# Tile 0's raw queries and keys read out by ScalarE, VectorE's set-up behind the first x scalings, and tile 0's last x ahead of the new tokens' x

## The chip, the cores and the metric

One Trainium2 chip, all 8 of its cores. Every core runs the same program on its own two prompt streams and two running streams; nothing is passed between cores. The time is the device time of the slowest core in microseconds (us), and a kernel's time is the median over its runs. In the rows the engines are PE (TensorE's matrix multiplications), PEld (its weight loads), DVE (VectorE), ACT (ScalarE), POOL (GpSimd) and SP (SyncE, which only issues transfers). L1630 is line 1630 of the kernel before.

## The reference, cut to what matters

One layer of a streaming encoder. Each input row x is RMS-normalised and projected into 13 pieces. Some of them feed an mLSTM branch (mq, mk, mv, mo, mz, two gates), some an attention branch (aq, ak, av, az), some the gates of the merge (gm, ga). What the change touches is the start of the layer and the normalisation of the attention's queries and keys:

```
h = rms_norm(x, norm_g)                       # x * rsqrt(mean(x*x) + EPS) * g
z = einsum("btd,de->bte", h, w_in) + b_in     # split into mq, mk, mv, mo, mz, mi, mf, aq, ak, av, az, gm, ga
q = rms_norm(aq.reshape(B, T, A_HEADS, A_HEAD_DIM), q_g)
k = rms_norm(ak.reshape(B, T, A_HEADS, A_HEAD_DIM), k_g)
```

A core has 2 prompt streams of 2048 rows and 2 x 16 new rows of running streams, each row 1024 wide.

## The kernel before, in words

The prompt rows are worked off in tiles of 512 rows, tile 0 to tile 7, each in four pieces of 128 rows. The 2 x 16 new rows are a ninth tile, called SM, whose groups run right behind tile 0's with the same weights. Weights come as 256 KB chunks into a ring of twelve places. Their first use reads them as float32 through GpSimd's queue (L1852), which makes bfloat16 of them; SyncE writes most of them back as bfloat16 (L2004), and later tiles read that copy.

All engines follow one written order, `ORDER`, that `plan()` makes before the program is built. A step has a kind, a tile and a piece: `xa` (mean square and reciprocal root of a piece of x), `xc` (x scaled), `xb` (eight transposes on TensorE and their readout into `hT`), `fm` (a group of eight 128x512 matmuls, channels on the partitions), `tm` (the same with rows on the partitions), `fv`, `ft`, `fu` (what follows on a group), `gt`, `ge`, `sc`, `gc` (the gates' scan) and so on. Each step has a place on a line of group numbers, moved by the table `SHIFT`; every engine goes through `ORDER` and issues its share of each step, in that order. Semaphores join the engines; a wait stops everything behind it on the same engine.

At the start ScalarE issues the transfers of `cpack` (biases, conv weights and such) and of `ident_f` (a float32 identity); both count on one semaphore, `l_const`. GpSimd issues the identity in bfloat16 (`identb`, L1841), which the transposes need. SyncE issues the x pieces. VectorE begins with two memsets, waits for all of `l_const`, and does the set-up: seven small instructions on `cpack` (L1475 to L1484). Then come the steps of `ORDER`: for tile 0 they are xc 0, xc 1, xb 0, xb 1, xc 2, xc 3, xc SM, xb 2, xb SM, xb 3. The first projection group, mq.0, waits for the readout of xb 3 (`d_hT`).

A group of aq or ak is read out like this. ScalarE squares it from its PSUM bank into `qsq` (L1361). VectorE copies it with its bias added into one of two buffers `QR` (step `fv`, L1630), which frees the bank. TensorE sums the squares per head (L1081), ScalarE makes the reciprocal root in `rstd` with a Ln and an Exp (step `ft`, L1418 and L1421), and VectorE multiplies the two (step `fu`, L1680 for queries, L1693 for keys), which frees `QR` and `rstd`. The groups mz and az use the two `QR` buffers as well, there filled by ScalarE (L1382, L1385).

Of the kernel before, what the change touches and what calls it, by code (L numbers as in the profile page):

```python
# [10 lines left out]
ALU = mybir.AluOpType  # L11
# [236 lines left out]
def with_stores(order, LN, loads, first):  # L248
# [268 lines left out]
    ("xb", 0, 3): 0.4,  # L517
# [36 lines left out]
def plan():  # L554
# [3 lines left out]
    for i in range(NP):  # L558
# [133 lines left out]
class Tally:  # L692
# [58 lines left out]
def build_pass(first):  # L751
# [30 lines left out]
    with st:  # L782
# [83 lines left out]
        def v3(ap, a):  # L866
            return ap.rearrange("p (a b) -> p a b", a=a)
# [67 lines left out]
        def bank(s, n=0):  # L935
            return pB[BANK[(s, n)]]
# [4 lines left out]
        def room(s, n=0):  # L941
            return f"B{BANK[(s, n)]}", (s, n)
# [86 lines left out]
        def tensor_program(pe):  # L1029
            W = Waits(pe)  # L1030
            for C.pos, s in enumerate(ORDER):
# [222 lines left out]
        def scalar_program(act):  # L1254
            W = Waits(act)
            for dst, src in [(cpack, cpack_d), (ident_f, ident_d)]:
                act.dma_start(out=dst[:], in_=src).then_inc(*tick("l_const", dst.name, 16))
            W.wait_ge(*at("o_half", 0))
            act.activation(out=rho[:, 0:4], in_=mhalf[:, 0:4], func=AF.Ln, scale=-1.0).then_inc(*tick("a_first", 0))
            for C.pos, s in enumerate(ORDER):  # L1260
# [73 lines left out]
                elif kind == "fm":  # L1334
# [52 lines left out]
                    else:  # L1387
# [82 lines left out]
        def vector_program(dve):  # L1470
# [3 lines left out]
            W.wait_ge(*C.total("l_const"))  # L1474
            dve.tensor_copy(out=v3(Gexs[:, :], 2)[:, :, 0:1], in_=stm.unsqueeze(2))  # L1475
            dve.tensor_scalar(out=bfm_h[:], in0=bfm, scalar1=0.5, scalar2=None, op0=ALU.mult)
            dve.tensor_scalar(out=relc, in0=relc, scalar1=-1.0, scalar2=None, op0=ALU.mult)
            dve.tensor_tensor(out=bmz[:], in0=bfm[:, BIAS_CH["mz"]:BIAS_CH["mz"] + 4], in1=mg, op=ALU.mult)
            dve.tensor_scalar(out=cw, in0=cw, scalar1=0.5, scalar2=None, op0=ALU.mult).then_inc(*tick("d_set", "cw"))
            W.wait_ge(*at("d_set", "cw"))  # L1480
            dve.tensor_tensor(out=cwb[:].unsqueeze(2), in0=bfm[:, 0:8].unsqueeze(2), in1=v3(cw, 8)[:, :, 3:4], op=ALU.mult) \
                .then_inc(*tick("d_set", "cwb"))
            W.wait_ge(*at("d_set", "cwb"))
            dve.scalar_tensor_tensor(out=cwb[:], in0=cb, scalar=0.5, in1=cwb[:], op0=ALU.mult, op1=ALU.add) \  # L1484
                .then_inc(*tick("d_set", "small"))
            for C.pos, s in enumerate(ORDER):
# [22 lines left out]
                elif kind == "xb":  # L1509
                    j, n, c0 = s[2], xrows(t), T.subs[s[2]]["c0"]  # L1510
                    W.wait_ge(*C.total("l_const"))
# [16 lines left out]
                elif kind == "sc":  # L1528
# [30 lines left out]
                    else:  # L1559
                        W.wait_ge(*at("a_dec", (t, gi)))  # L1560
# [62 lines left out]
                elif kind == "fv" and s[2] in ("aq", "ak"):  # L1623
                    f = ("fm",) + key
                    ch = BIAS_CH[s[2]] + s[3]
                    W.wait_ge(*at("a_sq", key))
# [32 lines left out]
                elif kind == "fu" and sm:  # L1659
                    W.wait_ge(*at("a_rstd", key)); W.wait_ge(*at("d_qr", key)); W.wait_ge(*at("d_set", "zeros"))  # L1660
# [537 lines left out]
```

## Time and profile before

| | before |
|---|---|
| time, median of 3 runs | 1235.32 us (1233.44 to 1236.38) |
| the profiled execution's own time | 1233.1 us |
| its span, slowest core (core 1) | 1231.6 us |
| spans of the eight cores | 1226.6 to 1231.6 us |
| busy: PE, DVE, ACT, POOL | 96%, 70%, 61%, 27% |
| DMA | 222.91 MB, mean 181 GB/s |

The page counts an engine's busy time over the whole span of the slowest core. The first tenth of the span differs from the rest: in slices of 30.8 us the PE row of the page reads 4789999..., so only there TensorE is short of work for a longer time. Trace times count from the first instruction of the core that is shown.

### The profile page before, as it was taken

To read this page: it belongs to the slowest core of one execution; us is meant where nothing else is said; L and a number is where in the kernel's file an instruction comes from. 1 tells how busy PE (TensorE), PEld (TensorE's weight loads), DVE (VectorE), ACT (ScalarE), POOL (GpSimd) and SP (SyncE) were. 2 spreads that over 40 slices of the span, in tenths; PEclk is the share of its full clock that TensorE was granted. 3 is DMA by queue.
4 is the path that set the end of the run, shared out by engine and by line. 5 is a ranking of instruction groups with operands and counts; after the bars stand their busy time and mean duration, and the time that the engine had idled before them with its cause. 6 is when DMAs were issued, how large, how long until landed. Compare 5 with 4: busy or idle time off the path is not lost.

```text
span 1231.6 us, 29206 instructions; the slowest of 8 cores (1226.6 to 1231.6 us)
## 1 busy us (share of the span) xinstructions
PE 1180.6 (96%) x8674; PEld 599.5 (49%) x8674; DVE 865.1 (70%) x1687; ACT 753.1 (61%) x1561; POOL 327.1 (27%) x556
## 2 busy tenths in 40 slices
PE   4789999999999999999999999999999999999998
PEld 2344555454444554445544454445544455445553
DVE  4778878546885679836897478846797468875535
ACT  4766866646666576566665475666656667667430
POOL 4224432443211322123221222123221222131313
PEclk9988999999999999999999999999999999999999
DMA  9996996997756557574645656465654646466473
GB/s 189 199 227 141 212 192 156 195 268 187 223 164 182 161 154 217 159 227 140 196 155 172 205 146 212 132 191 156 187 174 150 181 130 212 148 217 197 138 233 117
DMA packets 117639, 222.91 MB, mean 181 GB/s; under 512 B 13984, under 2 KB 15792, under 8 KB 117232
## 3 DMA queue, kind: packets, MB, share of 16 engines
q1 hardware_dynamic: 102000, 192.98, 51.1%
q0 software_dynamic: 14736, 26.80, 14.1%
q8 instruction: 76, 1.25, 0.4%
q10 hardware_dynamic: 752, 1.27, 0.4%
q14 instruction: 75, 0.61, 0.2%
HBM read 205.47 MB, written 40.17 MB: 199 GB/s over the span
## 4 chain that ended last, share of the span: by engine, by line
PE 75%; DVE 13%; issue 6%; ACT 3%; DMA 1%; DVEq 1%; POOL 0%; POOLq 0%; SPq 0%; ACTq 0%
PE ps_B L1060 40%; PE ps_B L1236 9%; PE ps_B L1070 8%; PE ps_B L1248 6%; DVE sb_CA L1611 5%; PE ps_B L1161 3%; PE ps_B L1177 2%; DVE sb_qkT L1621 2%; PE ps_B L1043 1%; PE ps_B L1081 1%; DMA sb_scr<-x_p 1%; PE ps_B L1119 1%; DVEq L746 1%; PE ps_B L1224 1%; DVE sb_ybuf L1834 1%
## 5 line engine op out<-in xcount | busy, mean ns | idle before, releaser
L1060 PE MATMUL ps_B<-sb_hT,sb_ring 128*128 128x512 bf16 x2816 | 662.8, 383 | 2.7 <-DVE sb_hT L1522 1.5
L1060 PEld LDWEIGHTS ps_B<-sb_hT,sb_ring 128*128 128x128 bf16 x2816 | 265.0, 99 | 303.2 <-issue 16.4
L1454 ACT ACTIVATE sb_PT<-ps_B 128x512 bf16<-128x512 f32 x280 | 149.4, 601 | 63.5 <-PE ps_B L1161 59.0
L1611 DVE SCALAR_TENSOR_TENSOR sb_CA<-sb_zr,sb_cpack,sb_CA 128x512 f32<-128x512 bf16 x192 | 149.8, 780 | 21.6 <-POOL sb_zr L1882 6.3
L1970 POOL TENSOR_TENSOR sb_mixT<-sb_scr 128x512 bf16<-128x512 f32 x60 | 77.6, 1293 | 228.2 <-DVE sb_scr L1827 199.0
L1394 ACT ACTIVATE sb_thg<-ps_B,sb_bfm_h 128x512 bf16<-128x512 f32 x120 | 82.5, 694 | 67.0 <-PE ps_B L1060 64.2
L1070 PE MATMUL ps_B<-sb_ring,sb_hT 128*128 128x512 bf16 x512 | 121.6, 381 | 1.2 <-DVE sb_hT L1522 1.1
L1248 PE MATMUL ps_B<-sb_ring,sb_mixT 128*128 128x512 bf16 x512 | 120.0, 379 | 1.9 <-POOL sb_mixT L1970 0.9
L1827 DVE SCALAR_TENSOR_TENSOR sb_scr<-sb_thg,ps_B 128x512 f32<-128x512 bf16 x116 | 76.4, 683 | 37.0 <-PE ps_B L1236 33.9
L1936 POOL TENSOR_TENSOR sb_rho<-sb_wcol,sb_mhalf 128x4 f32<-128x4 f32 (+1 forms) x34 | 41.4, 1217 | 208.4 <-DVE sb_wcol L1746 189.0
L1361 ACT ACTIVATE sb_qsq<-ps_B,sb_cpack 128x512 bf16<-128x512 f32 x64 | 43.8, 685 | 62.6 <-PE ps_B L1060 62.4
L1347 ACT ACTIVATE sb_zr<-ps_B,sb_cpack 128x512 bf16<-128x512 f32 x64 | 44.5, 695 | 56.9 <-PE ps_B L1060 37.5
L1783 DVE TENSOR_TENSOR sb_PT<-sb_PT,sb_EBM 128x512 bf16<-128x512 bf16 (+1 forms) x128 | 65.4, 553 | 15.1 <-ACT sb_PT L1454 15.0
L1248 PEld LDWEIGHTS ps_B<-sb_ring,sb_mixT 128*128 128x128 bf16 x512 | 48.2, 98 | 55.4 <-issue 3.3
L1070 PEld LDWEIGHTS ps_B<-sb_ring,sb_hT 128*128 128x128 bf16 x512 | 48.4, 98 | 54.1 <-issue 2.9
L1852 POOL DMA_DIRECT2D sb_ring<-w_all x84 | 48.1, 579 | 71.0 <-PE ps_B L1060 42.1
L1236 PE MATMUL ps_B<-sb_haT,sb_ring 128*128 128x512 bf16 x256 | 65.7, 379 | 0.0
L1377 ACT ACTIVATE sb_TH<-ps_B,sb_bfm_h 128x512 bf16<-128x512 f32 x64 | 44.3, 692 | 31.3 <-PE ps_B L1060 30.7
L1418 ACT ACTIVATE sb_rstd<-ps_B 128x512 f32<-128x512 f32 x64 | 37.9, 593 | 40.3 <-PE ps_B L1081 26.8
L1834 DVE SCALAR_TENSOR_TENSOR sb_ybuf<-ps_B,sb_ybuf 128x512 f32<-128x512 f32 (+1 forms) x58 | 39.8, 686 | 29.3 <-PE ps_B L1248 25.2
L1236 PE MATMUL ps_B<-sb_hmT,sb_ring 128*128 128x512 bf16 x224 | 57.5, 379 | 0.0
L1161 PE MATMUL ps_B<-sb_aqT,sb_KTr 64*128 64x128 bf16 x1120 | 50.9, 219 | 0.8 <-DVE sb_KTr L1693 0.8
(262 smaller groups left out, 1747.0 us busy)
## 6 DMA issues: line engine op xcount, KB each, us to landing
sb_ring<-wscr SPq DMA_DIRECT2D x460, 256.0 KB, 3.8
sb_ring<-w_all POOLq DMA_DIRECT2D x84, 256.0 KB, 10.5
wscr<-sb_ring SPq DMA_DIRECT2D x68, 256.0 KB, 7.7
sb_xin<-x_p SPq DMA_DIRECT2D x30, 512.0 KB, 5.0
sb_ybuf<-x_p SPq DMA_DIRECT2D x56, 256.0 KB, 4.0
y_p<-sb_ybuf SPq DMA_DIRECT2D x56, 256.0 KB, 2.9
v_p<-sb_stage SPq DMA_DIRECT2D x8, 256.0 KB, 2.9
k_p<-sb_KTr POOLq DMA_DIRECT2D x2, 1024.0 KB, 5.9
```

The costliest lines, as they stand in the source:

```text
L1060: i = pe.matmul(tokens(bank(s)[:, 0:NT], t), lhsT=wv[:, kc, :], rhs=hT_of(t, kc), start=(kc == 0), stop=(kc == 7))
L1070: i = pe.matmul(bank(s)[:, :], lhsT=hTs[:, 64 * kc:64 * kc + 128] if sm else hTv[p][:, kc, c0:c0 + n], rhs=v3(chunk(q), 2)[:, kc % 2, :], ...
L1161: i = pe.matmul(bank(s, 2 * pair + hh)[:, i4 * 128:(i4 + 1) * 128], lhsT=KTv[r, slot, c4, kt * 128:(kt + 1) * 128], rhs=aqTv[r, c4, c0:c0 ...
L1236: i = pe.matmul(bank(s, m)[:, 0:NT], lhsT=wbp[:, m, cc, :], rhs=src[:, cc, 0:NT], start=(cc == 0), stop=(cc == 3))
L1248: i = pe.matmul(bank(s)[0:n, :], lhsT=mixv[sm][:, dc, c0:c0 + n], rhs=v3(chunk(q), 2)[:, dc % 2, :], start=(dc == 0), stop=(dc == 7))
L1394: act.activation(out=thgv[gates_of(t, hf)][:, toff, 0:NT], in_=pb[:, 0:NT], func=AF.Tanh, bias=bfm_h[:, ch:ch + 1], scale=0.5).then_inc(*t ...
L1454: act.activation(out=PT[:, o:o + 512], in_=bank(s, n)[:, :], func=AF.Exp, scale=0.125) \
L1611: dve.scalar_tensor_tensor(out=acc, in0=zr[z][:, jt:jt + 512], scalar=cw[:, ch * 4 + jt:ch * 4 + jt + 1], in1=acc, op0=ALU.mult, op1=ALU.a ...
L1783: i = dve.tensor_tensor(out=PTv(nk)[:, hh, hs, lo:hi, :], in0=PTv(nk)[:, hh, hs, lo:hi, :], in1=EBMv[:, hh, hs, e0:e0 + hi - lo, :], op=AL ...
L1827: dve.scalar_tensor_tensor(out=scrv[halves(t, d4)][:, m, 0:NT], in0=thgv[gates_of(t, hf)][:, 4 * m + d4, 0:NT], scalar=1.0, in1=bank(s, m) ...
L1834: dve.scalar_tensor_tensor(out=yroom(y)[0:n, :], in0=bank(s)[0:n, :], scalar=0.25, in1=yroom(y)[0:n, :], op0=ALU.mult, op1=ALU.add).then_i ...
L1970: pool.tensor_tensor(out=mixv[sm][:, dc, 0:NT], in0=scrv[halves(t, s[3])][:, 0, 0:NT], in1=scrv[halves(t, s[3])][:, 1, 0:NT], op=ALU.add) \
```

## The change

Three things, and what they need:

- The step `fv` of aq and ak of tile 0 (eight groups) goes from VectorE to ScalarE: an activation with the function Identity and the group's bias, at the same place of `ORDER`. It counts on a new semaphore `a_qr`, frees the bank, and now ScalarE waits for the `QR` buffer. Tiles 1 to 7 and SM stay on VectorE.
- VectorE's set-up stands in its step xb 0 of tile 0, so behind the scalings xc 0 and xc 1. It waits for `cpack` alone: `ident_f` has a semaphore of its own, `l_ident`, for which the two later users of `ident_f` wait.
- The steps of tile 0's x run as xc 0, xc 1, xb 0, xb 1, xc 2, xc 3, xb 2, xb 3, xc SM, xb SM.

```diff
-    ("xb", 0, 3): 0.4,
...
             light += [(-3.2, (k, t, j)) for k, t, j in (("xc", 0, 0), ("xc", 0, 1), ("xb", 0, 0), ("xb", 0, 1), ("xc", 0, 2), ("xc", 0, 3),
-                                                        ("xc", SM, 0), ("xb", 0, 2), ("xb", 0, 3), ("xb", SM, 0))]
+                                                        ("xb", 0, 2), ("xb", 0, 3), ("xc", SM, 0), ("xb", SM, 0))]
...
-            for dst, src in [(cpack, cpack_d), (ident_f, ident_d)]:
-                act.dma_start(out=dst[:], in_=src).then_inc(*tick("l_const", dst.name, 16))
+            for dst, src, sem in [(cpack, cpack_d, "l_const"), (ident_f, ident_d, "l_ident")]:
+                act.dma_start(out=dst[:], in_=src).then_inc(*tick(sem, 0, 16))
...
+                elif kind == "fv" and t == 0 and s[2] in ("aq", "ak"):
+                    ch = BIAS_CH[s[2]] + s[3]
+                    for e in turn(f"QR{QRN[key] % 2}", key):
+                        W.wait_ge(*e)
+                    act.activation(out=QR[QRN[key] % 2][:, 0:NT], in_=bank(("fm",) + key)[:, 0:NT], func=AF.Identity,
+                                   bias=bfm[:, ch:ch + 1], scale=1.0).then_inc(*tick("a_qr", key, ends=[room(("fm",) + key)]))
...
                 elif kind == "xb":
                     j, n, c0 = s[2], xrows(t), T.subs[s[2]]["c0"]
-                    W.wait_ge(*C.total("l_const"))
+                    if (t, j) == (0, 0):
+                        W.wait_ge(*C.total("l_const"))
+                        (the seven instructions of the set-up, unchanged)
...
                 elif kind == "fv" and s[2] in ("aq", "ak"):
+                    if t == 0:
+                        continue
...
-                    W.wait_ge(*at("a_rstd", key)); W.wait_ge(*at("d_qr", key)); W.wait_ge(*at("d_set", "zeros"))
+                    W.wait_ge(*at("a_rstd", key)); W.wait_ge(*at("a_qr" if t == 0 else "d_qr", key)); W.wait_ge(*at("d_set", "zeros"))
```

## Rows read from the trace of the kernel before

**Rows 1.** The page, section 1: busy time, share of the span, instructions.
```profile
PE 1180.6 (96%) x8674; PEld 599.5 (49%) x8674; DVE 865.1 (70%) x1687; ACT 753.1 (61%) x1561; POOL 327.1 (27%) x556
```

**Rows 2.** All cores: span, mean granted TensorE clock (1 is full speed).
```profile
core 1: 1231.6 us, clock 0.989
...
core 5: 1231.5 us, clock 0.994
```

**Rows 3.** Stages of core 1: length, busy PE PEld DVE ACT POOL, clock, DMA share, GB/s.
```profile
86.00:109.00 23.00, 19.61 (x136) 9.38 (x134) 18.51 (x36) 17.50 (x54) 9.03 (x13) 0.97 0.99 220
109.00:140.00 31.00, 29.79 (x228) 15.49 (x228) 23.79 (x55) 24.32 (x60) 13.55 (x26) 0.89 0.70 132
```

**Rows 4.** PE's waits, core 1: us in total, times, longest.
```profile
PE ps_B L1091 <- DVE sb_decd L1563: 10.9, 2, 9.6
```

**Rows 5.** Timeline, core 1, 0 to 24 us: start, length, engine, line, [idle before <-releaser].
```profile
9.31 0.15 DVE L1475 COPY sb_Gexs<-sb_cpack 4x2 f32<-4x2 f32 x1 [7.24 <-DMA sb_ident_f<-ident]
...
10.28 1.42 DVE L1507 TENSOR_SCALAR sb_PT<-sb_xin,sb_rsx 128x1024 bf16<-128x1024 f32 x2
...
11.18 1.86 PE L1043 MATMUL ps_B<-sb_identb,sb_PT 128*128 128x128 bf16 x16 [11.18 <-DVE sb_PT L1507]
...
14.57 0.20 ACT L1308 ACTIVATE sb_rsx<-sb_rsx 128x1 f32<-128x1 f32 x1
14.57 0.74 DVE L1507 TENSOR_SCALAR sb_PT<-sb_scr,sb_rsx 128x1024 bf16<-128x1024 f32 x1
...
17.39 1.34 PE L1043 MATMUL ps_B<-sb_identb,sb_PT 32*128 32x32 bf16 x16 [0.92 <-DVE sb_PT L1507]
...
18.83 1.23 DVE L1522 TENSOR_TENSOR sb_hT<-ps_B,sb_cpack 128x1024 bf16<-128x1024 bf16 x1
...
20.20 3.57 PE L1060 MATMUL ps_B<-sb_hT,sb_ring 128*128 128x512 bf16 x8 [1.48 <-DVE sb_hT L1522]
```

**Rows 6.** DMA issues, core 1, 0 to 30 us: KB, us from issue to landing.
```profile
sb_identb<-ident POOLq DMA_DIRECT2D x1, 32.0 KB, 8.6
```

**Rows 7.** The same, core 5, 0 to 20 us.
```profile
sb_identb<-ident POOLq DMA_DIRECT2D x1, 32.0 KB, 10.5
```

**Rows 8.** Timeline, core 5, PE, 12 to 38 us.
```profile
12.35 1.87 PE L1043 MATMUL ps_B<-sb_identb,sb_PT 128*128 128x128 bf16 x16 [12.35 <-DVE sb_PT L1507]
...
36.76 1.46 PE L1060 MATMUL ps_B<-sb_hT,sb_ring 128*128 128x512 bf16 x6 [1.69 <-DMA sb_ring<-w_all]
```

**Rows 9.** Timeline, core 1, SP and PE, 31 to 38.5 us.
```profile
34.20 0.32 SPq L2004 DMA_DIRECT2D wscr<-sb_ring  x1
...
34.48 1.89 PE L1060 MATMUL ps_B<-sb_hT,sb_ring 128*128 128x512 bf16 x8
```

**Rows 10.** Groups by form, core 1: count, busy us, mean ns, idle before.
```profile
L1630 DVE TENSOR_SCALAR sb_QR<-ps_B,sb_cpack 128x512 bf16<-128x512 f32 x64 | 47.3, 742 | 0.5 <-ACT sb_qsq L1361 0.3
...
L1385 ACT ACTIVATE sb_QR<-ps_B,sb_cpack 128x512 bf16<-128x512 f32 x32 | 21.8, 682 | 0.0
```

**Rows 11.** Timeline, core 1, 80 to 125 us.
```profile
80.66 0.61 PE L1043 MATMUL ps_B<-sb_identb,sb_xs 128*128 128x128 bf16 x8 [0.73 <-DVE sb_xs L1507]
...
83.09 0.69 ACT L1361 ACTIVATE sb_qsq<-ps_B,sb_cpack 128x512 bf16<-128x512 f32 x1 [1.19 <-PE ps_B L1060]
...
103.54 1.91 DVE L1507 TENSOR_SCALAR sb_xs<-sb_xin,sb_rsx 128x1024 bf16<-128x1024 f32 x1
103.83 1.06 POOL L1916 TENSOR_TENSOR sb_ybuf<-sb_ybuf,sb_gcols 128x516 f32<-128x516 f32 x1
...
107.49 0.21 PE L1119 MATMUL ps_B<-sb_vu,sb_SW 16*16 16x129 bf16 x1 [1.18 <-DVE sb_SW L1729]
...
121.43 1.28 ACT L1377 ACT_TABLE_LOAD   x1 [0.75 <-PE ps_B L1060]
...
124.14 0.38 PE L1108 MATMUL ps_B<-sb_identb,sb_qkT 128*128 128x128 bf16 x4 [1.21 <-ACT sb_QR L1385]
```

**Rows 12.** A stage of core 5; columns as in rows 3.
```profile
109.00:140.00 31.00, 29.95 (x265) 16.62 (x265) 26.33 (x61) 26.17 (x63) 15.82 (x30) 1.00 0.84 165
```

More of the change, by code:

```diff
@@ L1085, in tensor_program @@
                     gi, L = g["gi"], T.subs[g["subs"][0]]["n"]
-                    W.wait_ge(*at("a_R3", key)); W.wait_ge(*at("a_R1e", key)); W.wait_ge(*at("d_decd", key)); W.wait_ge(*at("o_set", "ones"))
+                    W.wait_ge(*at("a_R3", key)); W.wait_ge(*at("a_R1e", key)); W.wait_ge(*at("d_decd", key)); W.wait_ge(*at("o_set", "ones")); W.wait_ge(*C.total("l_ident"))
                     for e in turn(*room(s)):
@@ L1473, in vector_program @@
             dve.memset(aqs, 0.0).then_inc(*tick("d_set", "zeros"))
-            W.wait_ge(*C.total("l_const"))
[L1475 to L1485, printed above, removed]
             for C.pos, s in enumerate(ORDER):
@@ L1510, in vector_program @@
                     j, n, c0 = s[2], xrows(t), T.subs[s[2]]["c0"]
-                    W.wait_ge(*C.total("l_const"))
+                    if (t, j) == (0, 0):
+                        W.wait_ge(*C.total("l_const"))
+                        dve.tensor_copy(out=v3(Gexs[:, :], 2)[:, :, 0:1], in_=stm.unsqueeze(2))
+                        dve.tensor_scalar(out=bfm_h[:], in0=bfm, scalar1=0.5, scalar2=None, op0=ALU.mult)
+                        dve.tensor_scalar(out=relc, in0=relc, scalar1=-1.0, scalar2=None, op0=ALU.mult)
+                        dve.tensor_tensor(out=bmz[:], in0=bfm[:, BIAS_CH["mz"]:BIAS_CH["mz"] + 4], in1=mg, op=ALU.mult)
+                        dve.tensor_scalar(out=cw, in0=cw, scalar1=0.5, scalar2=None, op0=ALU.mult).then_inc(*tick("d_set", "cw"))
+                        W.wait_ge(*at("d_set", "cw"))
+                        dve.tensor_tensor(out=cwb[:].unsqueeze(2), in0=bfm[:, 0:8].unsqueeze(2), in1=v3(cw, 8)[:, :, 3:4], op=ALU.mult) \
+                            .then_inc(*tick("d_set", "cwb"))
+                        W.wait_ge(*at("d_set", "cwb"))
+                        dve.scalar_tensor_tensor(out=cwb[:], in0=cb, scalar=0.5, in1=cwb[:], op0=ALU.mult, op1=ALU.add) \
+                            .then_inc(*tick("d_set", "small"))
                     W.wait_ge(*at("p_x", key))
@@ L1559, in vector_program @@
                     else:
-                        W.wait_ge(*at("a_dec", (t, gi)))
+                        W.wait_ge(*at("a_dec", (t, gi))); W.wait_ge(*C.total("l_ident"))
                         if t in range(1, NP):
@@ L1673, in vector_program @@
                     qr = QRN[key] % 2
-                    W.wait_ge(*at("a_rstd", key)); W.wait_ge(*at("d_qr", key)); W.wait_ge(*at("d_set", "zeros"))
+                    W.wait_ge(*at("a_rstd", key)); W.wait_ge(*at("a_qr" if t == 0 else "d_qr", key)); W.wait_ge(*at("d_set", "zeros"))
                     done = [("rstd", key), (f"QR{qr}", key)]
```

## The prediction

> **What bounds the kernel now.** I read the page first: TensorE is busy for 1180.6 of 1231.6 us [rows 1], so the time is TensorE's work plus about 51 us in which it has none. A change that touches tile 0 alone can only shorten some of those 51 us, or lengthen them. PE's waits put the largest ones ahead of 125 us: the transposes' first start, 11.18 us [rows 5]; 10.9 us until the gates' scan is through on VectorE [rows 4]; then a row of short ones, of 0.73, 1.18 and 1.21 us [rows 11]. Behind 160 us TensorE is fed nearly all the time, so I take it that an offset won or lost by then stays to the end of that core. The time is that of the slowest core, and the two slowest stand level: core 1 with 1231.6 and core 5 with 1231.5 us [rows 2]. They are late for different reasons, so both are worked through below. Core 1 runs a stretch behind 109 us partly at the lower clock (granted clock 0.89, that is a part of it at 1.2 GHz), core 5 runs the same stretch at 2.4 GHz throughout [rows 3, 12].
>
> **The set-up behind the scalings.** On core 1 the set-up begins at 9.31 us, when the float32 identity has landed, and the two scalings start behind it at 10.28: it costs 0.97 us of VectorE [rows 5]. Moved behind them, it costs the same 0.97, but in a place where VectorE waited for the transposes. What is late next is the bfloat16 identity. It was issued at 1.6 us and took 8.6 us, so it is there at 10.2 [rows 6]; on core 5 it took 10.5, so it is there at 12.1, and the transposes started 0.25 later, at 12.35 [rows 7, 8]. With the same 0.25 core 1 can start at 10.45 in place of 11.18: 0.73 us won. Core 5 wins nothing, since it was waiting for that transfer already. The set-up must be done when the first transposes are. The two scalings end at 11.70 now; without the set-up ahead of them they end by 10.73, and the set-up by 11.70, at the latest. The first eight transposes end near 11.4 to 11.5, so at worst 0.2 to 0.3 us of the set-up stand uncovered; I count none.
>
> **x 3 ahead of the new tokens.** From the third scaling's start (14.57) to the first projection matmul (20.20) it takes 5.63 us now [rows 5]. After: scaling to transposes 0.90 (as 10.28 to 11.18), one block of transposes and the hand-over 1.05 (an estimate from 16 in 1.86), two readouts of 1.2, the SM scaling of 0.74, and then, still ahead of mq.0 in TensorE's queue, SM's transposes: a hand-over of 0.15 and about 0.3 (16 took 1.34, eight long ones 0.93 of it). The sum is 5.55. So this part gives 0.1 us only: mq.0 no longer waits for SM's readout, but it now stands behind SM's scaling and transposes. The fourth root on ScalarE ends at 14.77, the fourth scaling then at 15.5, just ahead of its transposes (15.7): covered.
>
> The head then gives core 1 0.73 + 0.1 = 0.8 us, core 5 0.1 us. Further on, mz.0 needs a weight chunk that GpSimd issues at a fixed time behind its own memsets. SyncE's store of it (34.20) shows its landing on core 1, 0.28 ahead of the matmuls [rows 9]; with TensorE 0.8 earlier they would wait 0.7 us for it. Core 5 waits 1.69 us there [rows 8] and still stands, at the gates' scan, where core 1 stands when both are counted from mq.0: that wait is hidden behind the scan, which VectorE and ScalarE set. Bounds of the head: 0 (the chunk's landing decides) to 0.95 us; I take 0.8 and 0.1.
>
> **The raw readouts.** Eight instructions of 742 ns leave VectorE, eight of 682 ns reach ScalarE [rows 10]. Engines overlap the end of one with the next; neighbours start about 0.66 and 0.58 us apart, so VectorE is relieved of 5.3 us and ScalarE takes on 4.6. Neither is on the path in full. No table load is added: such a readout of az stands between others without one of its own [rows 10]. By stretches, on core 1:
> - To 83 us (aq.0, aq.1). VectorE is behind here: x of tile 1 is scaled 0.66 earlier, so TensorE's wait of 0.73 ahead of its transposes and ScalarE's next input (83.09, idle 1.19 before) come 0.6 earlier [rows 11]. ScalarE has aq.1's readout ahead of aq.0's root, which sends VectorE's product 0.3 later. Net at ScalarE, with aq.2's readout: about 0.3 won.
> - 83 to 109 us (aq.2, aq.3, ak.0, ak.1). ScalarE is busy 17.5 of 23 us, VectorE 18.5 [rows 3]. Two readouts stand in ScalarE's unbroken stretch, +1.2, against three less on VectorE ahead of the scaling at 103.54. That one takes 1.91 us in place of 0.74 beside GpSimd's multiply at 103.83 [rows 11]; 0.8 earlier it would be through before it. The matmuls at 107.49 waited 1.18 us for VectorE; then GpSimd's own operand is late next, 0.3 earlier than before, so the gain here ends at 0.85 us.
> - 109 to 124 us (ak.2, ak.3). TensorE bounds this one; ScalarE gets +1.2 ahead of the table load at 121.43, where it was idle for 0.75. So 0.4 of the 0.85 is lost again, and the start at 124.14, which waited for ScalarE, is 0.45 earlier.
>
> Added waits: ScalarE waits for a `QR` buffer, behind it stand the Ln and Exp of the same groups; the buffer of the group two before is free in each case by the rows, since its product precedes on VectorE by more than the root needs. Bounds of this part: all eight on ScalarE's path and nothing returned, 4.6 us slower; all three PE waits named (0.73, 1.18, 1.21) gone, 3.1 us faster. I take 0.45, near the rows at 121.43 and 124.14.
>
> That scaling has a rule in the Trainium skill. The 1.91 us beside a multiply of GpSimd is what the row shows [rows 11]. By the Trainium skill (SBUF — State Buffer, "Who interferes with whom") VectorE and GpSimd share a port pair that one of them holds for a whole instruction, and whoever issues second is blocked. By that rule the trace agrees, and the gain turns on which of the two comes first.
>
> On ScalarE's price the row shows 682 ns [rows 10]. The Trainium skill (ScalarE: Activation LUTs, "What ACT_TABLE_LOAD costs") gives about 280 ns + 0.833 ns per element for an activation with a bias per partition, an estimate of 706 ns here, less 93 overlapped; the sum would be 4.9 in place of 4.6 us.
>
> **The sum.** Core 1: 0.8 + 0.45 = 1.25 us, so 1230.35. Core 5: 0.1 + 0.45 = 0.55, so 1230.95, and it is the slowest now. The slowest span falls from 1231.6 to about 1230.9: 0.7 us faster, 0.06%. Against the profiled execution's own 1233.1 that is 1232.4. The median of the runs shown is 1235.3, 2.2 us above that execution, so the predicted time is 1235.3 - 0.7 = 1234.6, in round numbers. What this kernel's measurement can tell from no change is about 0.2%, 2.5 us: my forecast lies inside.
>
> **The rivals.**
> - *Faster, by the clock.* Core 1's stretch behind 109 us goes back to 2.4 GHz, because TensorE's hole before it shrinks. Priced from the rows: mq.0's eight matmuls take 3.57 us at 1.2 GHz, mz.0's 1.89 at 2.4 GHz [rows 5, 9], so about 1.7 us for each such group, and some one and a half groups: 2.6. For it: core 5, with the same order of work, had no such stretch. Against it: core 5 is as late without it, so the slowest core wins only where most cores win something. Time: 1234.6 - 2.6 = 1232.0.
> - *Nothing arrives.* The identity on five or so cores, the weight chunk on others, and a hidden middle: 1235.3. For it: core 5 wins only 0.1 in the head.
> - *Slower: ScalarE becomes the bound of tile 0's attention.* The place is ScalarE from 83 to 122 us, the price 0.58 us a readout. It decides once ScalarE's idle time of 1.19 and 0.75 us is used up, and VectorE's relief no longer opens anything. All eight then count: +4.6, less the head's 0.7: 1239. A middle form, only aq.2 to ak.3 less the idle 0.75, and TensorE falling to 1.2 GHz in the longer hole on a core that had none of it, gives +2.7 + 2.6 - 0.7, also near 1240. Against it: the waits at 80.66 and 107.49 are for VectorE, not for ScalarE.
> - *The change does not do what it says* is little likely: set-up and readouts have rows of their own and can be seen to move.
>
> **How the numbers follow.** Forecast (0.2 to 2 us faster) 0.48; nothing arrives 0.17; faster by the clock 0.22; slower by ScalarE 0.13. The first two lie within 0.2% of 1235.3. The third lies at -3.3, of which I count nine tenths as more than 2.5 faster, and a few hundredths of the forecast's tail with it; of the fourth a part (three readouts on the path, about 1 us net) is still inside. That gives faster 0.25, same 0.63, slower 0.12. The range reaches from the clock's case, 1231.8, to half way into the slower one, 1237.0.
>
> **What would show it.** Set-up rows behind the second scaling, and transposes starting at about 10.45 on a core whose identity is early, unmoved on one whose identity is late; mq.0's first matmul at 19.4 on a core like core 1; a DMA wait of some 0.7 us ahead of mz.0; eight Identity rows on ScalarE of about 0.68 us between 72 and 121 us; the wait ahead of L1119 shorter, the wait ahead of L1108 not shorter. I am wrong if the start of L1108, counted from mq.0, comes later than before (then ScalarE binds), or if the slowest core ends more than 2.5 us earlier without any change of the granted clock.

## The result, and the profile after

The changed kernel runs in 1233.0 us (median of 18 runs), the kernel before beside it in 1234.64 us. The ratio is 0.9983, 95% interval [0.9976, 0.9989]: 2.1 us faster (1.4 to 3.0), where 0.7 was forecast. A second series, with 12 runs of the changed kernel, gave 0.9989 [0.9977, 1.0000], 1.4 us. In some runs of most kernels the cores of one die have a much lower granted clock and the time is up to a sixth longer; ratios and mean spans leave those runs out.

Each run also lists the span and the mean granted clock of every core, and that tells smaller things apart than the slowest core does. The mean span of a core was 1229.4 us before (91 runs in three series: 1229.34, 1229.54, 1229.41) and 1228.2 after (28 runs in two: 1228.16, 1228.33), each mean good to about 0.2: 1.2 us less. From the granted clock follows how long a core was at 1.2 GHz, twice (1 - clock) times its span: 17.3 to 17.4 us before, 16.1 and 16.4 after, each good to 0.3 to 0.5 us. Where TensorE has work all the time, 1 us at 1.2 GHz costs up to 0.5 us, so up to 0.5 of the 1.2 us is clock and 0.7 or more is shorter work (an estimate; some of the time at 1.2 GHz falls on waits and costs nothing).

The page of the kernel after, section 1, and three of its cores (span, mean granted TensorE clock), as [rows 1, 2]:

```profile
PE 1165.1 (95%) x8516; PEld 598.9 (49%) x8674; DVE 859.3 (70%) x1679; ACT 756.9 (61%) x1569; POOL 327.0 (27%) x556
```

```profile
core 1: 1227.3 us, clock 0.996
...
core 5: 1228.3 us, clock 0.995
core 6: 1231.3 us, clock 0.993
```

VectorE has eight instructions fewer and ScalarE eight more; TensorE's total can't be compared, since 158 matmul records are missing here. The slowest core is now core 6; core 1 ends 4.3 us earlier than before and core 5 3.2. Of core 1's 4.3, most is clock. Its stages, columns as in [rows 3], whose clock was 0.97 and 0.89:

```profile
86.00:109.00 23.00, 20.20 (x142) 9.90 (x141) 16.20 (x33) 19.45 (x57) 9.05 (x13) 1.00 1.04 201
109.00:140.00 31.00, 29.23 (x263) 16.19 (x260) 23.63 (x56) 27.92 (x66) 15.60 (x31) 1.00 1.01 210
```

VectorE went from 18.5 to 16.2 of 23 us, ScalarE from 17.5 to 19.5 and, in the second stage, from 24.3 to 27.9 of 31. Both engines' shifts go the way that was foretold, and the clock is full in both.

The head of core 1 (start, length, engine, line), as [rows 5]:

```profile
7.52 0.75 DVE L1500 TENSOR_SCALAR sb_PT<-sb_xin,sb_rsx 128x1024 bf16<-128x1024 f32 x1 [5.46 <-ACT sb_rsx L1307]
...
10.99 0.75 DVE L1500 TENSOR_SCALAR sb_PT<-sb_xin,sb_rsx 128x1024 bf16<-128x1024 f32 x1 [2.72 <-ACT sb_rsx L1307]
...
11.24 1.87 PE L1042 MATMUL ps_B<-sb_identb,sb_PT 128*128 128x128 bf16 x16 [11.24 <-DMA sb_identb<-ident]
11.66 0.17 DVE L1506 COPY sb_Gexs<-sb_cpack 4x2 f32<-4x2 f32 x1
...
12.62 2.36 DVE L1527 TENSOR_TENSOR sb_hT<-ps_B,sb_cpack 128x1024 bf16<-128x1024 bf16 x2
14.90 0.75 DVE L1500 TENSOR_SCALAR sb_PT<-sb_scr,sb_rsx 128x1024 bf16<-128x1024 f32 x1
...
20.36 1.03 PE L1059 MATMUL ps_B<-sb_hT,sb_ring 128*128 128x512 bf16 x2
```

The first scaling comes 2.8 us earlier. The second does not: it waits 2.72 us for the root of x 1 (L1307). The transposes wait for the bfloat16 identity, as on all eight cores, and start at 11.24 in place of 11.18. mq.0 starts at 20.36, before it was 20.20.

The root of x 1 itself, on core 1 before and then after:

```profile
9.47 0.20 ACT L1308 ACTIVATE sb_rsx<-sb_rsx 128x1 f32<-128x1 f32 x1
```

```profile
10.69 0.20 ACT L1307 ACTIVATE sb_rsx<-sb_rsx 128x1 f32<-128x1 f32 x1
```

It came 1.2 us later in the second profile, because x 1 landed later there; the identity landed at 10.99 in place of 10.25. Two executions differ by that much on one core.

Further on, core 1 between 80 and 122 us, as [rows 11]:

```profile
83.29 0.69 ACT L1360 ACTIVATE sb_qsq<-ps_B,sb_cpack 128x512 bf16<-128x512 f32 x1 [0.74 <-PE ps_B L1059]
...
103.47 0.75 DVE L1500 TENSOR_SCALAR sb_xs<-sb_xin,sb_rsx 128x1024 bf16<-128x1024 f32 x1
...
104.36 1.06 POOL L1923 TENSOR_TENSOR sb_ybuf<-sb_ybuf,sb_gcols 128x516 f32<-128x516 f32 x1
105.24 0.75 DVE L1700 SCALAR_TENSOR_TENSOR sb_KTr<-sb_QR,sb_cpack,sb_rstd 128x512 bf16<-128x512 bf16 x1 [1.02 <-ACT sb_rstd L1426]
105.37 1.51 POOL L1928 TENSOR_TENSOR sb_vu<-sb_mixT,sb_gcols 16x516 bf16<-16x516 bf16 x1
...
107.24 0.21 PE L1118 MATMUL ps_B<-sb_vu,sb_SW 16*16 16x129 bf16 x1 [1.30 <-POOL sb_vu L1928]
...
118.71 1.28 ACT L1376 ACT_TABLE_LOAD   x1
...
121.41 0.38 PE L1107 MATMUL ps_B<-sb_identb,sb_qkT 128*128 128x128 bf16 x4 [1.42 <-ACT sb_QR L1384]
```

The scaling that took 1.91 us takes 0.75 and is through before GpSimd's multiply begins. The wait ahead of L1118 is now for GpSimd's `vu`, no longer for VectorE, and 1.30 long in place of 1.18 because TensorE reaches it earlier. The table load is no longer preceded by idle time, and the wait ahead of L1107 is 1.42 in place of 1.21.

Three markers sum this up over the eight cores of a profile: from the gates' first matmul (L1090) to the first mc matmul (L1118), and from there to L1107. The first distance was 44.5 to 44.7 us before and is 43.4 to 43.8 after. The second was 13.7 to 13.8 on the cores that stayed at 2.4 GHz and 15.4 to 16.8 on four that did not; after it is 14.2 on seven cores and 15.6 on one.

### The profile page after: what moved, and what is told of

The parts are those of the page before. It is cut to its first block, busy times and chain, and to the rows that moved or that the text cites. A ratio compares the mean times of both kernels' runs of the same rounds, so it can differ in the third digit from the quotient of the medians.

```text
span 1231.3 us, 29043 instructions; the slowest of 8 cores (1223.5 to 1231.3 us)
## 1 busy us (share of the span) xinstructions
PE 1165.1 (95%) x8516; PEld 598.9 (49%) x8674; DVE 859.3 (70%) x1679; ACT 756.9 (61%) x1569; POOL 327.0 (27%) x556
## 4 chain that ended last, share of the span: by engine, by line
PE 71%; DVE 14%; issue 7%; ACT 3%; DMA 2%; POOL 1%; DVEq 1%; POOLq 0%; SPq 0%; ACTq 0%
PE ps_B L1059 37%; PE ps_B L1235 9%; PE ps_B L1069 7%; PE ps_B L1247 6%; DVE sb_CA L1616 5%; PE ps_B L1160 3%; PE ps_B L1176 2%; DVE sb_qkT L1626 2%; DMA sb_ring<-w_all 1%; PE ps_B L1080 1%; PE ps_B L1042 1%; DMA sb_scr<-x_p 1%; DVE sb_PT L1790 1%; DVEq L745 1%; DVE sb_ybuf L1841 1%
## 5 line engine op out<-in xcount | busy, mean ns | idle before, releaser
L1059 PE MATMUL ps_B<-sb_hT,sb_ring 128*128 128x512 bf16 x2712 | 645.0, 382 | 11.6 <-DMA sb_ring<-w_all 3.0
L1059 PEld LDWEIGHTS ps_B<-sb_hT,sb_ring 128*128 128x128 bf16 x2816 | 264.4, 98 | 302.3 <-issue 13.8
L1616 DVE SCALAR_TENSOR_TENSOR sb_CA<-sb_zr,sb_cpack,sb_CA 128x512 f32<-128x512 bf16 x192 | 149.7, 780 | 20.9 <-POOL sb_zr L1889 5.5
L1360 ACT ACTIVATE sb_qsq<-ps_B,sb_cpack 128x512 bf16<-128x512 f32 x64 | 43.8, 684 | 59.2 <-PE ps_B L1059 59.1
L1247 PEld LDWEIGHTS ps_B<-sb_ring,sb_mixT 128*128 128x128 bf16 x512 | 48.3, 98 | 55.5 <-issue 3.4
L1069 PEld LDWEIGHTS ps_B<-sb_ring,sb_hT 128*128 128x128 bf16 x512 | 48.3, 98 | 53.8 <-issue 2.1
L1423 ACT ACTIVATE sb_rstd<-ps_B 128x512 f32<-128x512 f32 x64 | 37.9, 592 | 38.4 <-PE ps_B L1080 25.7
L1235 PE MATMUL ps_B<-sb_hmT,sb_ring 128*128 128x512 bf16 x209 | 54.4, 379 | 1.2 <-issue 0.6
```

The lines of the kernel that those rows point to most:

```text
L1059: i = pe.matmul(tokens(bank(s)[:, 0:NT], t), lhsT=wv[:, kc, :], rhs=hT_of(t, kc), start=(kc == 0), stop=(kc == 7))
L1069: i = pe.matmul(bank(s)[:, :], lhsT=hTs[:, 64 * kc:64 * kc + 128] if sm else hTv[p][:, kc, c0:c0 + n], rhs=v3(chunk(q), 2)[:, kc % 2, :], ...
L1235: i = pe.matmul(bank(s, m)[:, 0:NT], lhsT=wbp[:, m, cc, :], rhs=src[:, cc, 0:NT], start=(cc == 0), stop=(cc == 3))
L1247: i = pe.matmul(bank(s)[0:n, :], lhsT=mixv[sm][:, dc, c0:c0 + n], rhs=v3(chunk(q), 2)[:, dc % 2, :], start=(dc == 0), stop=(dc == 7))
L1616: dve.scalar_tensor_tensor(out=acc, in0=zr[z][:, jt:jt + 512], scalar=cw[:, ch * 4 + jt:ch * 4 + jt + 1], in1=acc, op0=ALU.mult, op1=ALU.a ...
```

## The experiments

Eight to twelve runs of each kernel. "Mean core" is the mean span of a core over a kernel's runs less that of the kernel before in the same series, good to about 0.3. "At 1.2 GHz" is worked out as above, from the same runs; the kernel before has 17.3 to 17.4 us. "Falls" counts the cores of the profile, one execution each, on which mc to L1107 was prolonged by a stretch at 1.2 GHz.

| kernel | ratio to before, 95% | mean core, us | at 1.2 GHz, us | gates to mc (median) | mc to L1107, full clock | falls |
|---|---|---|---|---|---|---|
| readouts alone | 0.9995 [0.9985, 1.0004] | -0.7 | 17.1 | 43.5 | 14.2 | 7 |
| set-up alone | 1.0000 [0.9986, 1.0014] | +0.3 | 18.5 | 44.8 | 13.7 | 5 |
| x order alone | 0.9995 [0.9985, 1.0004] | -0.5 | 16.2 | 44.6 | 13.8 | 5 |
| set-up and order | 1.0002 [0.9991, 1.0013] | +0.4 | 19.7 | 44.8 | 13.7 | 4 |
| the change again | 0.9989 [0.9977, 1.0000] | -1.2 | 16.4 | 43.7 | 14.2 | 6 |
| mc behind ak.2 | 0.9980 [0.9969, 0.9992] | -1.8 | 16.7 | 44.2 | 12.2 | 0 |
| early identity | 0.9986 [0.9976, 0.9997] | -1.0 | 17.6 | 43.4 | 14.2 | 4 |
| readouts twice | 1.0034 [1.0020, 1.0049] | +5.1 | 24.3 | 48.3 | 15.3 | 6 |
| early identity, set-up in the gap | 0.9982 [0.9971, 0.9994] | -1.7 | 17.1 | 43.5 | 14.2 | 4 |
| ak.2, ak.3 back | 0.9986 [0.9977, 0.9996] | -1.6 | 17.2 | 43.5 | 13.8 | 5 |
| queries alone | 0.9994 [0.9984, 1.0005] | -0.7 | 15.3 | 44.2 | 13.7 | 3 |
| the three edits | 0.9984 [0.9972, 0.9996] | -2.7 | 18.4 | 43.9 | 11.8 | 0 |

**The parts by themselves.** Each kernel holds one part of the diff shown above, the fourth two of them.

> The kernel before with the eight raw readouts of tile 0 moved to ScalarE and nothing else. Theory A (the middle and the clock): the gain of 2.1 us comes from the readouts. Counted from the first gates' matmul, the first mc matmuls come 1.0 us earlier on all eight cores (44.6 to 43.6), and fewer cores fall to 1.2 GHz behind them (mean time at 1.2 GHz between 95 and 160 us: 4.3 us before, about 1.7 with the change). So 1.5 to 2.2 us faster than before. Theory B (the head): the x order and the moved set-up carry part of it; then this kernel wins at most 1.0 us. Theory C (my forecast's sum): 0.45 us.

> The kernel before with VectorE's set-up behind the first scalings and the float32 identity on its own semaphore, nothing else. Theory A: the transposes wait for the bfloat16 identity on most cores (in the profile of after on all eight), so their start stays at 11.3 to 11.7 on the mean, and the time is that of before within 0.5 us. Theory B: 0.7 us faster, with transposes starting 0.7 earlier on the cores whose identity is early.

> The kernel before with x 3 of tile 0 ahead of the new tokens' x, nothing else. Theory A: the first projection matmul comes at the same time after the first transposes as before within 0.2 us (8.9 to 9.3 us), and the time is that of before within 0.5 us. Theory B: 0.5 us or more faster, with mq.0 0.5 us earlier after the first transposes.

> The changed kernel with the eight readouts back on VectorE: set-up and order of x alone. Theory A: within 0.5 us of before, 4.3 us a core at 1.2 GHz between 95 and 160 us as before, the mc matmuls 44.5 us behind the gates' first. Theory B: 1 us or more faster. Theory C: 0.1 us faster.

The readouts alone shorten gates to mc by 1.0 us, and nothing else does. They also lengthen mc to L1107 by 0.4. That leaves 0.6, and 0.7 (good to 0.3) was measured: less than theory A's 1.5 to 2.2, and not to be told from theory C's 0.45. The set-up alone gives nothing (mq.0 at 20.9 us on the mean in place of 20.5), nor do set-up and order together. The order alone brings mq.0 0.2 us closer to the first transposes (8.90 in place of 9.08); its 0.5 us on the mean core are more than that explains and about twice their own error, and it spent 1.1 us less at 1.2 GHz, which can account for the rest. Theory B falls. The times at 1.2 GHz do not add up by parts: 17.1 (readouts), 18.5 (set-up) and 16.2 us (order) alone, 19.7 for set-up and order, 16.1 and 16.4 for all three, 17.3 before. Where the change's clock share comes from stays open. In the two kernels with the set-up moved and the readouts on VectorE, gates to mc is 0.3 longer; I did not find why.

Theory A's part on the clock falls as well: seven of eight cores fell behind mc. These two cores of the kernel with readouts alone do the same work. Here are their stretches (length, PE busy, clock, DMA share, GB/s), core 4 ahead of core 5, and the matmuls on either side:

```profile
105.00:125.00 20.00, 16.62 (x122) 0.91 0.84 170
...
105.00:125.00 20.00, 17.95 (x139) 1.00 0.94 196
```

```profile
106.75 0.21 PE L1119 MATMUL ps_B<-sb_vu,sb_SW 16*16 16x129 bf16 x1 [1.31 <-POOL sb_vu L1929]
...
122.46 0.38 PE L1108 MATMUL ps_B<-sb_identb,sb_qkT 128*128 128x128 bf16 x4 [1.42 <-ACT sb_QR L1385]
...
105.58 0.21 PE L1119 MATMUL ps_B<-sb_vu,sb_SW 16*16 16x129 bf16 x1 [1.30 <-POOL sb_vu L1929]
...
119.73 0.38 PE L1108 MATMUL ps_B<-sb_identb,sb_qkT 128*128 128x128 bf16 x4 [1.42 <-ACT sb_QR L1385]
```

The hole is 1.31 us on one and 1.30 on the other, the lines before it are the same, and yet core 4 needs 15.7 us to L1108 and core 5 14.15. So the length of the hole does not decide alone whether a core falls to 1.2 GHz.

**The change once more.**

> The changed kernel as it is, on the chip and in the rounds of the next three. If the 2.1 us are of the change, it is 1 to 2.5 us faster than before again, counted over the cores' spans too. Theory A2 (after the single parts: 1.0 us less from the gates to the mc matmuls through VectorE's relief, 0.4 us given back to ScalarE behind them, the rest a matter of how many cores fall to 1.2 GHz behind the hole of 1.3 us): 44.5 to 43.5 us from gates to mc on each core, and a number of cores with 1.2 GHz at 105 to 112 us that differs from the two of eight seen in the profile before. Rival (the three parts only together keep the clock up): again at most two of eight cores fall there.

Gates to mc came out at 43.4 to 44.1 on each core, again 1.0 less than before. But six of eight cores fell behind the hole; in the profile after it had been one. The rival falls in the form it had: the three parts together do not keep the clock up there in each run. That a core has 1 us less at 1.2 GHz over all runs is measured twice (16.1 and 16.4), and so are the 1.2 us of mean span; the 2.1 us of the first comparison hold some luck.

**The hole filled.** One entry of the table of shifts, and no other engine's order changes:

```diff
-    ("mc", "S", 1): -0.2,
+    ("mc", "S", 1): 0.6,
```

> The changed kernel with the new tokens' second mc group behind the next projection group (ak.2) on TensorE instead of ahead of it; no other engine's order differs. It fills the hole of 1.3 us at 106 us. Theory A2 (the hole costs itself, and the fall of the clock behind it): no core falls to 1.2 GHz between 100 and 120 us, and the time is 1 to 2.5 us below the changed kernel. Rival (the next wait takes its place: ak.2 and what follows is held by ScalarE anyway): the same time as the changed kernel within 0.5 us, with the wait ahead of L1107 (122 us) grown by about 1 us.

No core fell between 100 and 120 us, and from the gates to L1107 it takes 56.5 us on the mean (57.9 and 59.0 in the two profiles of the changed kernel, 59.5 before). The wait ahead of L1107 did not grow. Yet only 0.6 of the gain is in the mean span. On seven of eight cores the clock fell later, three times near 121 us, four times near 151. Core 0, columns as above:

```profile
105.00:125.00 20.00, 18.52 (x147) 1.00 0.93 175
125.00:145.00 20.00, 19.39 (x203) 1.00 1.08 208
145.00:165.00 20.00, 18.08 (x206) 0.91 1.06 191
```

L1107 to the end took 1109.1 us, in the changed kernel 1106.7 and 1107.5. The later falls are only a part of that. The 1379th VectorE instruction from the last (193.9 us before) starts at 191.9 us on the mean of the cores, against 192.7 and 194.0 in the two profiles of the changed kernel, so with the falls at 121 and 151 behind it this kernel still leads by 1.4 us. Then it loses at full clock: from there to the 1279th from the last it takes 75.7 us on every core, in the change as in the kernel before 75.1. As much is lost in the last kernel of the table, the other one that moves mc. Why is not shown. So between theory A2 and the rival: the hole and its fall went, and a part came back as falls behind later waits, a part otherwise.

**The head.** First only the identity (the transfers on ScalarE's queue in the other order, GpSimd's transfer out):

```diff
+            W.wait_ge(*C.total("l_ident"))
+            dve.tensor_copy(out=identb[:], in_=ident_f[:]).then_inc(*tick("c_ident", 0))
...
-            pool.dma_start(out=identb[:], in_=ident_d).then_inc(*tick("c_ident", 0, 16))
```

> The changed kernel with the bfloat16 identity made by VectorE from the float32 one, whose transfer is issued first on ScalarE's queue; GpSimd's own transfer of it is gone. So the wait that took the set-up's place in the head is taken away. Theory H1 (head gains are hidden behind the gates' scan and the weight chunks): transposes start near 10.5 us, mq.0 comes 0.7 to 1 us earlier, but the gates' first matmul comes at most 0.3 us earlier (mean 62.9) and the time is that of the changed kernel within 0.5 us. Theory H2 (my forecast: what the head wins stays to the end): 0.7 to 1.0 us faster than the changed kernel.

The transposes start at 9.1 us on the mean in place of 11.5, and mq.0 at 20.4 as before. The readouts into `hT` start 12.4 us on the mean in place of 12.7 and 12.9. So the identity hardly held the head, although it was what the transposes' row names. Then the seven set-up instructions moved from step xb 0 to step xc 1, ahead of the scaling:

> The kernel of id_early (bfloat16 identity made on VectorE, its float32 source issued first) with the set-up ahead of the second x scaling, where VectorE waits for x 1's root, instead of behind it. In id_early transposes start 2.3 us earlier than in the changed kernel, and mq.0 not at all. Theory H3 (x 1's transfer and the set-up behind its scaling hold mq.0, not the identity): now the readouts into hT follow the second scaling 0.7 instead of 1.6 us later, and mq.0 comes 0.8 to 1.0 us earlier (mean 19.5 to 19.8 in place of 20.5). If what the head wins stays to the end, the cores end 0.8 us earlier on the mean than in the changed kernel; if the gates' scan or the weight chunks hide it, the gates' first matmul stays at 63.0 to 63.4 us and the time too. Rival H2 (the identity alone holds the head): mq.0 as in id_early, 20.4.

mq.0 at 19.6 on the mean, the gates' first matmul at 62.0 in place of 63.0 and 63.4, the mean core 0.5 less than with the change as it was. Core 4 of this kernel:

```profile
6.79 0.75 DVE L1515 TENSOR_SCALAR sb_PT<-sb_xin,sb_rsx 128x1024 bf16<-128x1024 f32 x1 [1.43 <-ACT sb_rsx L1307]
...
8.49 0.16 DVE L1503 COPY sb_Gexs<-sb_cpack 4x2 f32<-4x2 f32 x1 [0.95 <-DMA sb_cpack<-cpack]
...
10.15 0.76 DVE L1515 TENSOR_SCALAR sb_PT<-sb_xin,sb_rsx 128x1024 bf16<-128x1024 f32 x1 [0.64 <-ACT sb_rsx L1307]
10.82 2.57 DVE L1529 TENSOR_TENSOR sb_hT<-ps_B,sb_cpack 128x1024 bf16<-128x1024 bf16 x2
...
13.31 0.74 DVE L1515 TENSOR_SCALAR sb_PT<-sb_scr,sb_rsx 128x1024 bf16<-128x1024 f32 x1
```

The set-up stands in a gap between the scalings, and the readouts into `hT` follow the second one directly: 10.82, against 12.11 on the same core in the second profile of the changed kernel, where the second scaling was at 10.35. Theory H3 holds: x 1's root sets the second scaling, and behind it the set-up counts in full once the transposes are ready. H1 falls: what the head wins is still there at the gates. Not all of it is seen in the mean span, 0.5 of 0.8; the 0.3 that are missing are no more than the error of such a difference.

**ScalarE's price.** A readout into a tile that nobody reads, ahead of each of the eight:

```diff
+                    act.activation(out=dummy[:, 0:NT], in_=bank(("fm",) + key)[:, 0:NT], func=AF.Identity,
+                                   bias=bfm[:, ch:ch + 1], scale=1.0).then_inc(*tick("a_dm", key))
```

> The changed kernel with each of tile 0's eight raw readouts done twice on ScalarE, the first into a tile that nobody reads: 8 x 0.58 to 0.68 us more on ScalarE, nothing on VectorE. Theory A2 (ScalarE is on the path only ahead of L1107 at 122 us): the gates-to-mc distance grows by at most 0.3 us, mc to L1107 by 1.0 to 1.5 us (ak.2, ak.3), so 1 to 1.8 us slower than the changed kernel. Rival (ScalarE is the bound of the whole stretch from 83 us): all of it counts, 4.6 us slower.

6.4 us more than the change on the mean core, more than the 4.6 of the rival. But not all of it is ScalarE's work: a core was at 1.2 GHz for 24.3 us in place of 16.4, which costs up to 4 us (an estimate, half of the difference). 2.4 us or more are left as work. Gates to mc grew by 4.2 us and mc to L1107 by 1.6 on the mean, by 1.1 on the two cores that had the full clock there. TensorE's waits show it entering (core 5):

```profile
84.58 0.38 PE L1107 MATMUL ps_B<-sb_identb,sb_mixT 128*16 128x128 bf16 x4 [0.62 <-DVE sb_mixT L1645]
86.30 3.04 PE L1069 MATMUL ps_B<-sb_ring,sb_hT 128*128 128x512 bf16 x8 [1.33 <-DVE sb_hT L1535]
...
98.94 1.89 PE L1069 MATMUL ps_B<-sb_ring,sb_hT 128*128 128x512 bf16 x8 [0.33 <-ACT sb_scr L1424]
...
108.37 0.61 PE L1042 MATMUL ps_B<-sb_identb,sb_xs 128*128 128x128 bf16 x8 [0.93 <-DVE sb_xs L1508]
```

The matmuls at 86.30 run partly at 1.2 GHz (3.04 us for eight in place of 1.89), and every core of this kernel falls there, between 86 and 89 us; at 98.94 ScalarE is named. The wait of 0.93 for `xs` is new as well: the scaling ahead of it runs beside GpSimd's multiply again, 2.1 us long on every core, and so what the change had won there is lost again. Theory A2 falls in its first half, which allowed gates to mc 0.3 us more: the waits of 0.62 (ahead of the fall) and 0.33 us are none on the cores of the changed kernel, and they alone are 0.9. In its second half it holds (1.0 to 1.5 foretold, 1.1 measured). The rival, all 4.6 us of work, does not hold either. How the growth up to mc divides between ScalarE and the falls can't be told, since all eight cores fell.

**Which readouts.** The condition of the move is `t == 0 and s[2] in ("aq", "ak")`; once ak.2 and ak.3 are taken out of it, once all of ak.

> The changed kernel with the readouts of ak.2 and ak.3 back on VectorE; six stay on ScalarE. Theory A2 (those two lie on ScalarE's path to the matmuls of L1107 at 122 us and cost 0.4 us there): from mc to L1107 13.8 us in place of 14.2 on the cores without a fall of the clock, gates to mc as in the changed kernel (43.5), so 0.4 us faster on the mean of the cores. Rival (VectorE needs the relief there): mc to L1107 14.2 or more, not faster.

> The changed kernel with only the four queries' readouts on ScalarE, the four keys' on VectorE. It tells where the 1.0 us between the gates and mc is won. Theory A2 (the scaling of tile 1's third x piece passes ahead of GpSimd's multiply once VectorE is 0.8 us ahead, and that takes aq.2 to ak.1): three quarters of it or less, gates to mc 43.8 to 44.2 us, and mc to L1107 13.8. Rival (the queries do it all): 43.5 us.

With ak.2 and ak.3 on VectorE gates to mc keeps its 43.5 and mc to L1107 goes back from 14.2 to 13.8, the mean core is 0.4 lower than with the change. With the queries alone gates to mc is 44.2, so the four queries bring 0.3 to 0.4 and ak.0 and ak.1 the rest. Their 0.7 on the mean core goes with 2 us less at 1.2 GHz than before (15.3), so it is no gain of the queries that could be shown. There VectorE is not yet early enough (core 3):

```profile
102.66 1.73 DVE L1500 TENSOR_SCALAR sb_xs<-sb_xin,sb_rsx 128x1024 bf16<-128x1024 f32 x1
104.31 1.53 DVE L1700 SCALAR_TENSOR_TENSOR sb_KTr<-sb_QR,sb_cpack,sb_rstd 128x512 bf16<-128x512 bf16 x1
```

```profile
102.77 1.06 POOL L1923 TENSOR_TENSOR sb_ybuf<-sb_ybuf,sb_gcols 128x516 f32<-128x516 f32 x1
103.78 1.51 POOL L1928 TENSOR_TENSOR sb_vu<-sb_mixT,sb_gcols 16x516 bf16<-16x516 bf16 x1
```

The scaling starts 0.11 us ahead of GpSimd's multiply and takes 1.73 us, and the product, which starts 0.53 behind GpSimd's next one, takes 1.53. In the profile after each took 0.75: there the scaling was through before the multiply began, and the product started 0.13 ahead of the next one.

The same holds over all profiles. In six kernels (before, set-up alone, order alone, both, queries alone, readouts twice) the scaling overlaps the multiply on all eight cores, takes 1.7 to 2.1 us, ends 0.6 us behind the multiply's end, and the wait ahead of mc is 1.18 us for VectorE. In the eight others it does not overlap and takes 0.75. With mc at its old place, gates to mc is 43.4 to 43.7 us by the median in these and 44.2 or more in the six.

**The three edits together**, the head's, ak.2 and ak.3, and mc behind ak.2:

> The three edits together on the changed kernel: the head's, ak.2 and ak.3 back on VectorE, and the new tokens' second mc group behind ak.2. If the gains add (head 0.8, klast 0.4, mc_late 0.6 us by the mean of the cores' spans): 1.8 us faster than the changed kernel, 3 to 3.5 us faster than before. If a later fall of the clock takes back what is won, as behind mc_late: 0.5 us faster than the changed kernel or less.

They nearly add up in the mean core: 2.7 us less than before (3 to 3.5 foretold), 1.5 less than the change (1.8 foretold). By the slowest core it is less: the mean of the slowest spans is 1230.4 us against 1231.4 for the change and 1232.9 before, and the ratio, 0.9984, can't be told from that of the change. In both kernels that move mc the marker itself stands behind ak.2. A core spends 18.4 us at 1.2 GHz here against 16.4. The best time in the table by its ratio is mc behind ak.2, by the mean core this one; the intervals of the ratios overlap.

## Why the prediction was right or wrong

The time of 1233.0 us lies in the range (1231.8 to 1237.0) and within 0.2% of before, as was likeliest. The size was two to three times too small: 2.1 us by the first comparison, 1.5 by all runs of the slowest core (1232.9 to 1231.4), 0.7 forecast. That the forecast was not further off is in part luck. The head's 0.8 us, its largest term, was wrong, but the sum took core 5 as the slowest, which had only 0.1 of it; and a share of the clock came in that the sum did not have. By steps:

- **What bounds the kernel.** Held in the main: the markers of the gain and the losses lie ahead of 160 us. That an offset won by then stays to the end held only to several tenths. From 193 to 1065 us the clock is full on every core of every profile, and yet the same work takes different times in different kernels, alike on all eight cores of each. From VectorE's 1079th instruction from the last to its 479th (424 to 861 us) it took 436.3 us before, 435.8 and 435.6 with the change, 435.5 with the readouts alone, 436.6 with the queries alone, 435.2 with the early identity; in the 57 us ahead of it the change lost 0.6 (57.3, before 56.7), and with ak.2 and ak.3 back only 0.1 (56.8). These are as large as the forecast, and the cause stays open. That the time is core 1's or core 5's did not hold; in the profile after it is core 6, and which core is slowest changes from run to run.
- **The head, 0.8 us on core 1 and 0.1 on core 5.** Failed, and this is the step that failed most. I let core 1's transposes start at 10.45; they started at 11.24, and the readouts into `hT` came no earlier. mq.0 was foretold at 19.4 and came at 20.36. Two things were not seen. The second scaling needs x 1's root, and on seven of the eight cores before it started only 0.1 to 0.3 us behind it, so there the set-up had stood in time that was nearly idle. Core 1 was the exception: its root was ready at 9.67 and the set-up did hold the scaling, until 10.95. In the profile after, x 1 and the identity landed later on that core, and on the mean of the cores the second scaling started at 10.85 before and at 10.96 after. And the identity landed later than 10.2 on most cores. Counted from its landing, which takes the chance of the landing out, the transposes start 0.3 to 0.4 us later with the set-up ahead and 0.24 with it behind, on the mean: that is all that the move wins. The 0.2 to 0.3 us of the set-up that I had not counted took it back: the readouts follow the transposes' start by 1.12 us before, by 1.26 with the change, and on core 1 by 1.38. The bound that held was the lower one, 0.
- **The order of x, 0.1 us.** Held: 0.2 by the kernel with the order alone.
- **mz.0 waits for its weights.** Held in kind and not in size: core 1 waited 2.02 us for a chunk where 0.7 was foretold; the head gained nothing, so this has no price.
- **The readouts to 109 us, 0.85.** Held, with 1.0 measured on every core, and for the reason given: the scaling at 103.5 passes before GpSimd's multiply, and then GpSimd's operand is late next. I had also said that the wait ahead of L1119 gets shorter; it got longer (1.30), and only the start came earlier. On that scaling the Trainium skill (SBUF — State Buffer, "Who interferes with whom") has the one that issues second blocked for the whole instruction. The traces agree in that the two do not share: 0.75 us apart, 1.73 and 1.91 when both overlap. By the rows' start times they do not agree, and the prediction was wrong to say so: the scaling starts 0.1 to 0.5 us ahead of the multiply and is the one delayed, until 0.6 us behind the multiply's end, while the multiply keeps its 1.06 us. What counts here is that the scaling is through before the multiply begins.
- **109 to 124 us, 0.4 lost.** Held to the tenth: 13.8 became 14.2 at full clock, and went back with ak.2 and ak.3 on VectorE. An Identity on ScalarE took 677 ns on core 1 (682 taken from the rows), where the estimate from the Trainium skill (ScalarE: Activation LUTs, "What ACT_TABLE_LOAD costs") was 706.
- **The sum of the readouts, 0.45.** By the markers it should have been 0.6; readouts alone gave 0.7, good to 0.3.
- **The clock as a rival, 2.6 us.** Mis-sized in kind: I made it all or nothing for one core. It is a chance on each core in each run. With the change a core has about 1 us less at 1.2 GHz, up to 0.5 us of time, and which part of the change does that is not shown. Core 1 of the profile is a case of it: 16.65 us from mc to L1108 before, where cores at full clock took 13.8, so its 2.6 was a fair price for one core; the kernel's time takes only a part. The price itself was read from mq.0's eight matmuls. Core 1's granted clock has no entry ahead of 25.7 us and reads 1.00 there, so that they ran at 1.2 GHz is inferred from 3.57 against 1.89 us.
- **Slower, by ScalarE.** Nearer than its 0.13: eight readouts more cost 6.4 us, up to 4 of them by the clock. The idle time named as its limit (1.19 and 0.75) was indeed nearly gone, 0.74 and none.

So the sum of the measured steps is 0 + 0.6 in the work and up to 0.5 in the clock, near the 1.2 of the mean core. The slowest core won more: 0.2 to 0.3 more in the second series and over all runs, which is within the error, and 0.9 more in the first, whose interval (1.4 to 3.0) leaves 1.2 out. That rest is not explained.

## What to carry to other kernels

Ahead of pricing a step that is moved off the start, ask when the next input of the same engine would have come without it: a row that "waits for VectorE" can hide a transfer that lands a moment later, and only the landing tells. A stretch of work moved from one full engine to another gains only as far as the second has idle time; here six readouts were better than eight by 0.4 us at the markers, and eight more on the second engine cost several times what the first eight had won. Where two engines get in each other's way, moving one of them far enough that it is through before the other starts is worth more than the time that is moved. Where single tenths are in question, compare distances between markers on every core, keep apart the cores whose clock fell, and check that the end of the kernel moved with the marker; here it did so only to several tenths. One core of one profile can have a transfer land 1 us earlier than in the next, so read a landing from all cores.

## What the runs showed of the hardware

- Two cores with the same instructions and the same hole of 1.3 us ahead of them differ: one stays at 2.4 GHz, the other falls to 1.2 and takes 15.6 to 15.7 us in place of 14.2. Over kernels with a hole of 1.2 to 1.3 us there between one and seven of eight cores fell. What decides it stays open.
- With the hole filled, no core fell there. The clock fell behind a later wait on seven of eight cores, with all three edits on four of eight.
- A fall behind one of the small waits between 84 and 95 us came on one or two cores of seven of the kernels, and on all eight with the readouts doubled. It costs 2.4 to 3.0 us up to mc: in the kernel with the head's edit 45.9 on two cores, 43.1 to 44.0 on the others.
- VectorE's scaling of 128x1024 takes 0.75 us alone. Beside GpSimd's multiply of 1.06 us it takes 1.7 to 2.1, on all 48 cores of six kernels, although its row starts 0.1 to 0.5 us ahead; GpSimd's row is not longer for it.
- At full clock, stretches of the same work far behind the change differ between kernels by up to 1.4 us in 436, with at most 0.4 us between the cores of one profile.
